# Start of a two-layer trunk kernel: conditioning vector first on DVE, lower bounds between the first modulation sums, mask conversion two copies earlier

### Which function is being tuned?

```python
def adaln(cond, w, b):
    m = jax.nn.silu(cond) @ w + b                 # shifts, scales and gates of the two norms
    return jnp.split(m[:, None, :], ADA_CHUNKS, axis=-1)

lb_soft = jax.nn.softmax(hgrn_lb.astype(jnp.float32), axis=0)
lb_all = jnp.cumsum(lb_soft, axis=0) - lb_soft[0:1]   # layer 0: zeros, layer 1: a sigmoid
...
def pre_mix(x, cond, lw):
    sh1, sc1, g1, sh2, sc2, g2 = adaln(cond, lw['w_ada'], lw['b_ada'])
    h = rmsnorm(x, lw['norm1_g']) * (1 + sc1) + sh1
    return split_cols(h @ lw['w_in']), (g1, sh2, sc2, g2)
...
def forget(z, lbd):
    f = lbd + (1.0 - lbd) * jax.nn.sigmoid(z)
```

### What does the change do?

DVE no longer begins with the lower bounds (`lbs`). It finishes the conditioning vectors first, as soon as ScalarE's first exponential is there. The difference and the zeros of the lower bounds follow the first weighted sum; their addition and reciprocal follow the second copy. The conversion of the mask to bytes moves from behind the last copy to ahead of the last two.

```diff
             dve.memset(eps[:, :], EPS).then_inc(head, 1)
             n_head[0] += 1
-            dve.wait_ge(lb_diff, 16)
-            dve.tensor_tensor(lbs[:, 1, :], lbraw[:, 0, :], lbraw[:, 1, :], ALU.subtract).then_inc(lb_diff, 1)
-            dve.memset(lbs[:, 0, :], 0.0).then_inc(head, 1)
-            n_head[0] += 1
-            dve.wait_ge(start_exp, 2)
-            first(dve.tensor_scalar(lbs[:, 1, :], lbs[:, 1, :], 1.0, None, ALU.add))
-            first(dve.reciprocal(lbs[:, 1, :], lbs[:, 1, :]))
+            dve.wait_ge(start_exp, 1)
             first(dve.tensor_scalar(cneg[:, :, :], cneg[:, :, :], 1.0, None, ALU.add))
             first(dve.reciprocal(cneg[:, :, :], cneg[:, :, :]))
             dve.tensor_tensor(cond[:, :, :], cond[:, :, :], cneg[:, :, :], ALU.mult).then_inc(cond_ready, 1)
...
+            def lower_bounds():
+
+                dve.wait_ge(start_exp, 2)
+                first(dve.tensor_scalar(lbs[:, 1, :], lbs[:, 1, :], 1.0, None, ALU.add))
+                first(dve.reciprocal(lbs[:, 1, :], lbs[:, 1, :]))
+
             dve.wait_ge(cond_ready, 1)
             sum_first(0)
+            dve.wait_ge(lb_diff, 16)
+            dve.tensor_tensor(lbs[:, 1, :], lbraw[:, 0, :], lbraw[:, 1, :], ALU.subtract).then_inc(lb_diff, 1)
+            dve.memset(lbs[:, 0, :], 0.0).then_inc(head, 1)
+            n_head[0] += 1
             take_first(0)
             sum_first(1)
             take_first(1)
+            lower_bounds()
             take_first(2)
             sum_first(2)
             take_first(3)
             sum_first(3)
             for n in range(4, HEAD_PAIRS):
+                if n == HEAD_PAIRS - 2:
+                    dve.wait_ge(loaded, 16 * n_loads)
+                    first(dve.tensor_copy(msk[:, :, :, :].rearrange("p d l t -> p (d l) t"), mraw))
                 take_first(n)
-            dve.wait_ge(loaded, 16 * n_loads)
-            first(dve.tensor_copy(msk[:, :, :, :].rearrange("p d l t -> p (d l) t"), mraw))
```

### What did one profiled run look like?

The page is one execution under the profiler, slowest core; times in us unless marked ns, Lnnn a source line. Parts: engine busy times, 40 slices in busy tenths (PEclk is TensorE's granted clock), DMA queues, the critical chain, the costliest instruction groups (busy, mean ns, idle before and its releaser), DMA issues.

```text
span 2567.0 us, 35782 instructions
## 1 busy us (share of the span) xinstructions
PE 2426.9 (95%) x13902; PEld 1703.3 (66%) x13902; DVE 1079.8 (42%) x2235; ACT 408.1 (16%) x700; POOL 265.5 (10%) x415
## 2 busy tenths in 40 slices
PE   6999988999999999999789999899999998999994
PEld 5857766555555488888676766755555556888882
DVE  5657544565553221111155765545565513111112
ACT  2222243000000210000023224310000003000002
POOL 0044232000000010000002532200000001000000
PEclk8999999999999999999999999999999999999997
DMA  8310100333332168898721001123433313888882
GB/s 321 116 34 34 60 24 26 123 123 115 140 123 99 50 227 315 309 312 309 276 101 54 34 23 44 34 77 112 143 128 123 117 64 118 309 312 309 311 302 105
DMA packets 59177, 382.26 MB, mean 149 GB/s; under 512 B 7152, under 2 KB 9632, under 8 KB 18336
## 3 DMA queue, kind: packets, MB, share of 16 engines
q1 hardware_dynamic: 47376, 338.19, 37.3%
q0 software_dynamic: 7872, 30.48, 3.3%
q10 hardware_dynamic: 3792, 11.78, 1.2%
HBM read 363.10 MB, written 21.53 MB: 150 GB/s over the span
## 4 chain that ended last, share of the span: by engine, by line
PE 93%; DVE 3%; issue 2%; ACT 1%; DMA 1%; POOL 0%; DVEq 0%; ACTq 0%; POOLq 0%
PE ps L671 35%; PE ps L828 18%; PE ps L835 9%; PE ps L689 5%; PE ps L717 3%; PE ps L777 3%; PE ps L949 3%; PE ps L663 2%; PE ps L1020 2%; PE ps L863 1%; PE ps L770 1%; PE ps L694 1%; PE ps L1034 1%; PE ps L886 1%; PE ps L1003 1%
## 5 line engine op out<-in xcount | busy, mean ns | idle before, releaser
L671 PE MATMUL ps<-h_sb,ring_sb 128*128 128x512 f32 (+1 forms) x2304 | 637.9, 435 | 0.0
L671 PEld LDWEIGHTS ps<-h_sb,ring_sb 128*128 128x128 f32 x2304 | 353.3, 191 | 275.8 <-issue 275.7
L828 PEld LDWEIGHTS ps<-scr_sb,ring_sb 128*128 128x128 f32 x4096 | 467.3, 192 | 33.4 <-issue 33.4
L828 PE MATMUL ps<-scr_sb,ring_sb 128*128 128x128 f32 x4096 | 467.9, 275 | 3.3 <-ACT scr_sb L1179 3.3
L1521 DVE SCALAR_TENSOR_TENSOR o_sb<-ring_sb,cond_sb,o_sb 128x256 f32<-128x256 f32 x672 | 296.0, 482 | 11.9
L835 PE MATMUL ps<-ring_sb,scr_sb 128*128 128x512 f32 x512 | 231.9, 595 | 1.2 <-DVE scr_sb L1434 1.2
L1446 DVE SCALAR_TENSOR_TENSOR fm_sb<-ps,cs_sb,fm_sb 128x1024 f32 (+1 forms) x48 | 61.6, 1284 | 288.6 <-PE ps L835 288.6
L835 PEld LDWEIGHTS ps<-ring_sb,scr_sb 128*128 128x128 f32 x512 | 92.3, 190 | 95.6 <-issue 94.0
L1173 ACT ACTIVATE scr_sb<-ps 128x640 f32<-128x640 f32 x64 | 45.0, 703 | 682.7 <-PE ps L671 682.7
L671 PE MATMUL ps<-tmr_sb,ring_sb 128*128 128x512 f32 (+1 forms) x512 | 139.5, 434 | 2.2 <-DVE tmr_sb L1425 2.2
L1423 DVE TENSOR_TENSOR scr_sb<-ps,scr_sb 128x640 f32<-128x640 f32 x48 | 39.6, 824 | 225.3 <-PE ps L671 225.3
(11 more groups left out here) (265 smaller groups left out, 2579.9 us busy)
## 6 DMA issues: line engine op xcount, KB each, us to landing
ring_sb<-ws SPq DMA_DIRECT2D x312, 1024.0 KB, 4.9
slot_y<-fm_sb POOLq DMA_DIRECT2D x16, 512.0 KB, 6.0
tmr_sb<-slot_rows POOLq DMA_DIRECT2D x14, 512.0 KB, 4.6
lpa_sb<-lpa ACTq DMA_DIRECT2D x2, 2562.0 KB, 8.6
slot_rows<-zeros POOLq DMA_DIRECT2D x8, 512.0 KB, 8.2
tmr_sb<-wb SPq DMA_DIRECT2D x8, 512.0 KB, 5.7
scr_sb<-wb SPq DMA_DIRECT2D x8, 512.0 KB, 5.6
x_sb<-xT ACTq DMA_DIRECT2D x1, 2560.0 KB, 19.6
```

Of the source, the lines that this page charges most:

```text
L671: mm = pe.matmul(dst[:, lo:hi_], w(k), src(k, lo, hi_), start=(k == 0), stop=(k == n_k - 1))
L828: mm = pe.matmul(dst[:, ft * P:(ft + 1) * P], w[:, k, :], hb[:, k, :], start=(k == 0), stop=(k == KT - 1))
```

### How fast was the old version?

| what | before |
|---|---|
| time, three runs | 2569.18, 2766.16, 2569.6 us; median 2569.6 us |
| the profiled execution's own time, and its span | 2568.61 us, span 2567.0 us |
| PE busy | 2426.9 us, 95% of the span |
| DVE busy | 1079.8 us, 42% |
| ACT busy | 408.1 us, 16% |
| chain that ended last | PE 93%, DVE 3%, issue 2%, ACT 1%, DMA 1% |
| first slice of 64 us: PE, DVE, granted PE clock, DMA busy (tenths) | 6, 5, 8, 8 |
| first slice: bytes moved | 321 GB/s |

### What happened to the run time?

Change in run time: +0.18%.

| | before | after |
|---|---|---|
| median of 20 runs each | 2568.82 us | 2572.99 us |
| ratio, 95% interval | | 1.0018, 1.0011 to 1.0025 |
| the profiled execution's span | 2567.0 us | 2573.6 us |
| TensorE's first product starts | 16.21 us | 7.17 us |
| the last constant lands | 26.3 us | 34.45 us |

The account below looks back on a forecast made before the run. The prediction took TensorE to bound the kernel (busy 95% of the span), with the change acting only in the first 60 us. Its terms, 0.5 x 3.7 + 0.8, gave about 2.6 us, 2.1 kept: 2567.5 us, range 2563.5 to 2572.

Parts of the forecast that it names:

- TensorE could start at about 7.4 us instead of 16.2: Before the first layer: conditioning vectors' exponential done at 6.65 us, some 0.7 us of DVE work behind it, first product 8.8 us earlier.
- the loads of the constants then bound the next step: At TensorE's third product: first two products over at about 21.2 us, last constant landing at 26.3, gain capped at 3.7 us.
- the earlier ring loads delay the tokens and the constants: In the start's loads: pair 0 read earlier, next ring loads issued earlier, DMA engines 80% busy; about half of 3.7 us kept.
- the mask conversion's move gives 0.8 us: Between the last copy and the first layer: the conversion leaves the chain from 58.07 to 58.84 us, a gain of 0.8 us.
- the lower bounds cost nothing in their new places: On DVE before the first layer: the lower bounds' arithmetic falls into waits, at no cost.
- The way to the other side: At the start: constants landing past 34 us, TensorE's clock falling, about 2575 us, within 2%; no chance of its own given.
- The clock's part: In TensorE's longer wait for constants: its clock falls, so the sums of squares run slower; no separate size or chance given.
- The sum came to 2.6 us: Over the start: 0.5 x 3.7 + 0.8, about 2.6 us gained, of which 2.1 was kept as likeliest.

### Why was the prediction wrong?

The forecast was 2567.5 us, some 2 us faster; the kernel became 4.6 us slower. The main cause of the slowdown: the earlier conditioning vectors let SyncE's queue, which fills a ring with weight pairs of 1 MB, request its next pair 9 us earlier (14.2 us instead of 23.2). These loads pushed the landing of the last constant (the final gain, 4 KB, on ScalarE's queue) from 26.3 to 34.45 us, past the 30.0 us at which TensorE used to need it. TensorE's third product started at 34.50 us instead of 30.02. With the ring held until the constants had landed, and all else as in the change, the landing was at 26.4 us, and the time 2565.24 us instead of 2572.99. With two further loads of 1 MB added to the kernel before, and all else as there, the landing was at 33.75 us and the time 2572.43 us (ratio to before 1.0000 to 1.0018).

Point by point:

- That TensorE could start at about 7.4 us instead of 16.2, 8.8 us earlier: right. It started at 7.17 us.
- That the loads of the constants then bound the next step, and that the gain from there can be no more than 30.0 - 26.3 = 3.7 us: right as a bound, for a landing that stays. With the ring held until the constants had landed the third product started at 26.45 us, 3.6 us earlier than before.
- That the earlier ring loads delay the tokens and the constants and take back half of that bound: this is the step that failed. The mechanism was right for the constants and wrong for the tokens, which landed at 21.9 us, as before. The size was wrong: 1.9 us was taken back, without a row for that share, and the landing moved by 8.1 us. That is more than the whole bound, so the sign of the term changed from a gain of 1.9 us to a loss of 34.50 - 30.02 = 4.5 us. Three pairs (two behind TensorE's first two products, one behind DVE's first sum) were now requested by 21.0 us, and all three landed ahead of the last constant, at 27.4, 31.0 and 34.2 us; before the change none of them did. Three pairs at 414 GB/s take 7.6 us, close to the 8.1. Each of the last three loads of constants landed right behind one of the pairs, as every load had 144 packets whatever its size, and the DMA engines took about as many packets from one queue as from the other (148 and 149 from 21.9 to 27.4 us).
- That the mask conversion's move gives 0.8 us: right. From the start of the last copy to that of the layer's first copy it was 58.84 - 57.91 = 0.93 us before, and 62.78 - 62.57 = 0.21 after, 0.7 us less.
- That the lower bounds cost nothing in their new places: right. The reciprocal ran from 30.02 to 33.37 us, while TensorE waited for the constants until 34.45; with the ring so held it ran from 30.31 us beside TensorE's sums of squares, and the time was 4.0 us below that of before.
- The way to the other side (landing past 34 us, TensorE's clock falling in the longer wait, sums of squares later and slower, about 2575 us): the landing and the later start are what happened, 34.45 us and 2573 us, and should have been the forecast. The clock's part cost nothing in this stretch: the sums of squares took 11.23 us instead of 10.33, but the products behind them 10.74 instead of 11.62. Nor did these sums need the wait to be slow: before the change, with no wait ahead of them, their first part was slow too (7 in 3.4 us, then 29 in 7.0).
- The sum came to 2.6 us, of which the prediction kept 2.1; no row stands behind the 0.5 us left out.

The terms as measured, up to the first projection: +4.48 us for the third product's later start, -0.72 us for the mask, +0.18 us for the steps between, in all 66.22 - 62.28 = 3.94 us. The medians differ by 4.2 us. The profiled spans differ by 6.6; of the rest, 1.3 us lie in the first projection, in which TensorE's granted clock rose later (16.88 us for 15.62 in the chain), and the remainder in later stages that the change does not touch. No run isolated these two.

The order of the two queues' traffic is what the Trainium skill, "DMA: Bandwidth & Descriptors", section on queues, rings and completion order, describes: each DMA engine takes turns between the queues that have work for it, a packet at a time. The trace after the change agrees: 148 packets of ScalarE's queue and 149 of SyncE's from 21.9 to 27.4 us. The same page's section on bandwidth puts the ceiling of the fabric into SBUF at 435 GB/s. The trace agrees over longer stretches (426 GB/s from 4 to 21.7 us before the change, 406 to 419 in the rows from 28 to 34 us after it), though single rows of 2 us read up to 497; so there was little left to hide three more pairs in.

What would have told it beforehand: by the prediction's own reckoning TensorE's first two products end 9 us earlier, at 21.2 us, so that three pairs are requested by then, while the DMA engines are full (share 0.99 at 414 GB/s up to 30 us). At that rate each pair ahead of the last constant costs some 2.5 us of landing (an estimate: 1.05 MB at 414 GB/s), and three of them 7.6 us.

### What carries over to other kernels?

When a step is moved earlier, follow what it frees: a ring slot read earlier is a load requested earlier, and while the DMA engines are full it can delay the loads still waiting on another queue. Price that by the megabytes that will land ahead of the awaited load, and find them by counting loads: here a load of 4 KB had as many packets (144) as a pair of 1 MB and landed right behind one. Pairs requested at 23.2 us, two to three microseconds ahead of the landing, cost nothing; pairs requested from 14.2 us on cost 8.1 us. A wait should count only what its reader needs: here TensorE waited for a final gain of 4 KB, and with a semaphore of their own for the constants the same change took 2565.85 us, and with the ring held until they had landed 2565.24 us, where 33 runs of the kernel before took 2569.27.

### What did the runs show of the hardware?

Every load of the start had 144 packets, from 4 KB to 2560, and two queues that both had work were served about packet for packet. So the seven loads of ScalarE's queue landed 0.1 to 0.3 us behind the pairs of the same place in SyncE's queue after the change: the first load, 8 KB, at 6.2 us behind pair 0 at 6.0, and the seventh, 4 KB, at 34.45 behind pair 6 at 34.2.

The 1.00 in the clock column of the first 35 us did not fit the durations. TensorE's products with the conditioning vectors (L886, two columns each) ran 11 in 2 us where the column says 1.00, and as slowly where it says 0.50, which is 1.2 GHz: the mean of one is 352 ns from 16 to 30 us and again from 46 to 56. From the kernel before:

```profile
20.00:22.00 2.00, 2.00 (x11) 2.00 (x11) 1.76 (x4) 0.00 (x0) 0.00 (x0) 1.00 1.01 427
...
42.00:44.00 2.00, 2.00 (x21) 2.00 (x19) 0.97 (x4) 1.53 (x2) 0.00 (x0) 1.00 0.00 0
...
46.00:48.00 2.00, 2.00 (x11) 2.00 (x11) 1.71 (x5) 0.00 (x0) 0.00 (x0) 0.50 1.06 451
...
64.00:66.00 2.00, 2.00 (x7) 1.59 (x7) 1.47 (x3) 2.00 (x5) 0.00 (x0) 0.64 0.00 0
```

From 42 to 44 us, with the clock at 1.00, 20 narrow products (those of L877 and L886) and one other ran in 2 us. The eight of L877, one column each, took 1.71 us at 30.02 us and 0.79 us at 42.05, both under a 1.00, and sixteen of them 3.43 us under a 0.50. So the first products probably ran at the lower level, and a clock column should be held against the durations of like instructions, at the start of a trace above all. The sums of squares show it too, in counts that mix two widths: from 31.6 us they ran slowly, 7 in 3.4 us, and from 35 us 29 in 7.0 us. After the change they ran 11 in 5.2 us from 36.3 us, and 26 in 6.0 us from 41.5. The first projection starts at 62.28 us before the change, and the column is back at 1.00 from the row of 66 us on. After it the projection starts at 66.22 us, and the column is at 1.00 from the row of 72 us on:

```profile
70.00:72.00 2.00, 2.00 (x6) 1.55 (x6) 1.47 (x3) 2.00 (x5) 0.00 (x0) 0.52 0.01 4
72.00:74.00 2.00, 2.00 (x11) 1.77 (x10) 0.55 (x2) 1.80 (x4) 0.00 (x0) 1.00 0.00 0
```

The projection took 15.62 us before and 16.88 after. No run of its own isolated this.
